# Recurrent heads with sample rows in four groups of 32 partitions, two states to a group

### Which function is being tuned?

```python
o_inter = einsum('bihk,bhkv->bihv', qc * exp(b), s)
att     = einsum('bihk,bjhk->bhij', qc * exp(b - mid), kc * exp(mid - b))
o_intra = einsum('bhij,bjhv->bihv', where(mask, att, 0), vc)
s_new   = exp(b_last) * s + einsum('bjhk,bjhv->bhkv', kc * exp(b_last - b), vc)
```

### What does the change do?

The sample rows are laid out in four groups of 32 partitions. Group g belongs to samples 2g and 2g+1, whose 8 rows it holds four times: three copies in float32r (high, low or high) and the exact rows in its last 8 partitions. An update product now takes 32 rows, and four of them, one from each group of partitions and each into its own bank, follow one another with one wait ahead of them and one signal behind. `k3m` holds two masked copies of the keys in place of eight. The even samples are updated first, then the odd ones, and the states are stored and loaded in that order. The samples' attention is made with eight products of 32 columns in place of two; what uses it (values, denominators) takes all 128 rows in place of 32. The setup makes the masks for this.

```diff
@@ setup: masks (GpSimd) and the sums of a wide mask (VectorE)
+            pool.memset(core.pmask[:], 1.0)
+            pool.memset(core.pseg[:], 1.0)
+            pool.memset(pairw[:], 1.0)
...
+                for i in (1, 2):
+                    st.then_wait(dve.tensor_tensor(pairw[:, :, 0], pairw[:, :, 0], pairw[:, :, i], ALU.add))
+                for q in range(1, 4):
+                    st.then_wait(dve.tensor_tensor(pairw[:, 0, 0], pairw[:, 0, 0], pairw[:, q, 0], ALU.add))
+                dve.tensor_copy(core.pair[:], pairw[:, 0, 0])
@@ heads
-        v3, k3m = sb("v3", [96, DV], F32R), sb("k3m", [96, NB, DK], F32R)
+        v3, k3m = sb("v3", [P, DV], F32R), sb("k3m", [P, 2, DK], F32R)
...
+        ORDER = tuple(range(0, NB, 2)) + tuple(range(1, NB, 2))
...
-            for b in range(NB):
-                pool_wait(pool, s["upd_done"], H * UPD + (2 * b + 2 + 4))
+            for b in ORDER:
+                pool_wait(pool, s["upd_done"], H * UPD + (8 * (b % 2) + 4 + b // 2 + 1 + 4))
@@ attention of the samples
+        def sample_att(pe, keys, queries):
+            for kt in range(2):
+                for g in range(4):
+                    c = S0 + PAIR * g - 3 * PAIR
+                    i = pe.matmul(B[4][TS * g:TS * g + TS, 384:416], keys[:, kt, c:c + TS], queries[:, kt], start=kt == 0, stop=kt == 1)
+            return i
...
-                for kt in range(2):
-                    i = pe.matmul(B[4][96:128, 384:416], Ek[:, kt, S0:T], DD[:, kt, G_QI + S0:G_QI + T],
-                                  start=kt == 0, stop=kt == 1)
-                i.then_inc(s["att"], 1)
+                sample_att(pe, Ek[:], DD[:, :, G_QI + S0:G_QI + T]).then_inc(s["att"], 1)
...
-                mm(B[4][:, S0:T], core.ones[96:128, :], att[96:128, 384:416], start=False, stop=False)
+                mm(B[4][:, S0:T], core.ones[:], att[:, 384:416], start=False, stop=False)
...
-                mm(bk[:, S0:T], vs[96:128, c], att[96:128, 384:416], start=False, stop=False)
+                mm(bk[:, S0:T], vs[:, c], att[:, 384:416], start=False, stop=False)
@@ state updates on TensorE
-            for i in range(i0, i1):
-                b, kt = i // 2, i % 2
-                pe.wait_ge(s["upd_done"], H * UPD + (i + 1))
-                pe.matmul(B[4 + i % 4][:, :], k3m[:, b, kt * P:(kt + 1) * P], v3[:], start=True, stop=True
-                          ).then_inc(s["upd"], 1)
+            for n in range(-(-i0 // 4), -(-i1 // 4)):
+                half, kt = n // 2, n % 2
+                pe.wait_ge(s["upd_done"], H * UPD + (4 * n + 4))
+                for g in range(4):
+                    rows = slice(TS * g, TS * g + TS)
+                    i = pe.matmul(B[4 + g][:, :], k3m[rows, half, kt * P:(kt + 1) * P], v3[rows, :], start=True, stop=True)
+                i.then_inc(s["upd"], 1)
@@ rows on ScalarE and VectorE
-                act.activation(v3[:], B[7][0:96, :], ACT.Copy)
-                act.activation(vs[96:128], B[7][96:128, :], ACT.Copy).then_inc(s["v_rows"], 1)
+                act.activation(v3[:], B[7][:, :], ACT.Copy)
+                act.activation(vs[:], B[7][:, :], ACT.Copy).then_inc(s["v_rows"], 1)
...
-                dve.tensor_tensor(k3m[:], B[6][0:96, 0:DK].unsqueeze(1).broadcast_to([96, NB, DK]),
-                                  core.seg[0:96].unsqueeze(2).broadcast_to([96, NB, DK]), ALU.mult).then_inc(s["k_rows"], 1)
+                dve.tensor_tensor(k3m[:], B[6][:, 0:DK].unsqueeze(1).broadcast_to([P, 2, DK]),
+                                  core.pair[:].unsqueeze(2).broadcast_to([P, 2, DK]), ALU.mult).then_inc(s["k_rows"], 1)
@@ state updates on VectorE
-            for i in range(i0, i1):
-                b, kt = i // 2, i % 2
-                dve.wait_ge(s["upd"], H * UPD + (i + 1))
-                dve.scalar_tensor_tensor(state[:, b, kt], state[:, b, kt], dec[:, kt, b:b + 1], B[4 + i % 4][:, :],
-                                         ALU.mult, ALU.add).then_inc(s["upd_done"], 1)
+            for n in range(-(-i0 // 4), -(-i1 // 4)):
+                half, kt = n // 2, n % 2
+                dve.wait_ge(s["upd"], H * (UPD // 4) + (n + 1))
+                for g in range(4):
+                    b = 2 * g + half
+                    dve.scalar_tensor_tensor(state[:, b, kt], state[:, b, kt], dec[:, kt, b:b + 1], B[4 + g][:, :],
+                                             ALU.mult, ALU.add).then_inc(s["upd_done"], 1)
```

More of the change, by code:

```diff
@@ L34 @@
 TS = NB * TD
+PAIR = 2 * TD
 T = TP + TS
@@ L92, in __init__ @@
         self.seg = sb("seg", [P, NB])
+        self.pmask, self.pseg, self.pair = sb("placed_mask", [P, TS]), sb("placed_seg", [P, NB]), sb("pair_of_batch", [P, 2])
         self.fold = sb("fold", [P, TS])
@@ L308, in setup @@
         segw = sb("seg_wide", [P, 4, NB])
+        pairw = sb("pair_wide", [P, 4, 3, 2])
         sq, var, r, t1 = sb("su_sq", [P, 4, T]), sb("su_var", [P, T]), sb("su_r", [P, T]), sb("su_t", [P, T])
@@ L356, in _ @@
             pool.affine_select(out=sg, in_=sg, compare_op=ALU.is_ge, fill=0.0, base=0,
-                               pattern=[[-TS, 4], [-TD, NB]], channel_multiplier=1).then_inc(msteps, 1)
+                               pattern=[[-TS, 4], [-TD, NB]], channel_multiplier=1)
+            pm, pg = (x.rearrange("p (g h t) -> p g h t", g=4, h=2) for x in (core.pmask[:], core.pseg[:]))
+            pool.affine_select(out=pm, in_=pm, compare_op=ALU.is_ge, fill=0.0, base=-3 * PAIR,
+                               pattern=[[-TS, 4], [-TD, 2], [0, TD]], channel_multiplier=1)
+            pool.affine_select(out=pg, in_=pg, compare_op=ALU.is_ge, fill=0.0, base=-3 * PAIR,
+                               pattern=[[-TS, 4], [-TD, 2], [0, 1]], channel_multiplier=1)
+            pool.affine_select(out=pairw[:], in_=pairw[:], compare_op=ALU.is_ge, fill=0.0, base=0,
+                               pattern=[[-TS, 4], [-PAIR, 3], [-TD, 2]], channel_multiplier=1).then_inc(msteps, 1)
             pool.wait_ge(msteps, 3)
@@ L361, in _ @@
             pool.affine_select(out=sg, in_=sg, compare_op=ALU.is_ge, fill=0.0, base=TD - 1,
-                               pattern=[[TS, 4], [TD, NB]], channel_multiplier=-1).then_inc(made, 1)
+                               pattern=[[TS, 4], [TD, NB]], channel_multiplier=-1)
+            pool.affine_select(out=pm, in_=pm, compare_op=ALU.is_ge, fill=0.0, base=3 * PAIR,
+                               pattern=[[TS, 4], [TD, 2], [1, TD]], channel_multiplier=-1)
+            pool.affine_select(out=pg, in_=pg, compare_op=ALU.is_ge, fill=0.0, base=3 * PAIR + TD - 1,
+                               pattern=[[TS, 4], [TD, 2], [0, 1]], channel_multiplier=-1)
+            pool.affine_select(out=pairw[:], in_=pairw[:], compare_op=ALU.is_ge, fill=0.0, base=TD - 1,
+                               pattern=[[TS, 4], [PAIR, 3], [TD, 2]], channel_multiplier=-1).then_inc(made, 1)
             for src, slot, row in plan[6:]:
@@ L565, in vector @@
             dve.tensor_copy(apad[:, 0:TP], a[:, 0:TP])
-            dve.tensor_copy(apad[:, 352:384], a[:, S0:T])
+            dve.tensor_copy(apad[:, 256:384].rearrange("p (g i s) -> p g i s", g=4, i=4)[:, :, 3], a[:, S0:T].rearrange("p (g s) -> p g s", s=PAIR))
             st.then_wait(dve.tensor_copy(am[:], a[:]))
@@ L594, in vector, with placed, plain @@
             dve.sem_inc(self.done, 1)
+def placed(ap):
+    return ap.rearrange("p n (g i s) -> p n g i s", g=4, i=4)
+def plain(ap):
+    return ap.rearrange("p n (g s) -> p n g s", s=PAIR)
 G_QI, G_QR, G_QE, G_KI, G_KF, G_N = 0, T, T + 192, T + 224, T + 608, 2 * T + 608
@@ L619, in ab_mixers @@
         Dm = att
-        v3, k3m = sb("v3", [96, DV], F32R), sb("k3m", [96, NB, DK], F32R)
+        v3, k3m = sb("v3", [P, DV], F32R), sb("k3m", [P, 2, DK], F32R)
+        vs, kfull = sb("v_samples", [P, DV]), sb("k_samples", [P, DK])
         room = sb("few_rows", [P, 1024])
-        vs, kfull = room[:, 0:DV], room[:, DV:DV + DK]
         tailr, nout, npr = room[0:27, 0:512], room[0:NB, 512:768], room[0:1, 768:1024]
@@ L813, in t_att @@
                                   start=kt == 0, stop=kt == 1)
-                for kt in range(2):
-                    i = pe.matmul(B[4][96:128, 384:416], Ek[:, kt, S0:T], DD[:, kt, G_QI + S0:G_QI + T],
-                                  start=kt == 0, stop=kt == 1)
-                i.then_inc(s["att"], 1)
+                sample_att(pe, Ek[:], DD[:, :, G_QI + S0:G_QI + T]).then_inc(s["att"], 1)
             else:
                 qv, kv = DD[:, :, 0:T], DD[:, :, T:2 * T]
-                for row, n, c0, c1, i0, i1, j0 in ((0, 128, 0, 256, 0, 256, 0), (0, 128, 256, 384, 128, 256, 128),
-                                                   (96, 32, 384, 416, S0, T, S0)):
+                for c0, c1, i0, i1, j0 in ((0, 256, 0, 256, 0), (256, 384, 128, 256, 128)):
                     for kt in range(2):
-                        i = pe.matmul(B[4][row:row + n, c0:c1], kv[:, kt, j0:j0 + n], qv[:, kt, i0:i1],
```

(29 more changed lines are left out.)

### What did one profiled run look like?

One profiled execution on the slowest core, in us unless ns is written; L12 is line 12 of the kernel. 1 busy time (PEld: TensorE's weight loads), 2 busy tenths in 40 slices (PEclk: granted clock), 3 DMA queues, 4 the chain that ended last, 5 costly groups with the idle time before them and its releaser, 6 DMA issues. The chain is left out here.

```text
span 2154.4 us, 40601 instructions
## 1 busy us (share of the span) xinstructions
PE 2052.2 (95%) x14991; PEld 1922.2 (89%) x14991; DVE 1441.7 (67%) x2666; ACT 1013.7 (47%) x1541; POOL 281.6 (13%) x425
## 2 busy tenths in 40 slices
PE   5999999999999999999999699999999999989997
PEld 4898989998989999898999689989888888888997
DVE  7553747565649475685655668887888788885543
ACT  4444444443444344343243436557465564564444
POOL 1010202010101102020100021121211312201000
PEclk9899999999999999999999899999999999999998
DMA  5484858585947759496875376675665766666852
GB/s 151 138 273 122 277 150 305 153 292 152 294 121 229 227 168 291 127 310 210 294 250 189 95 210 185 181 213 172 212 194 173 214 188 202 204 219 199 275 185 84
DMA packets 337138, 437.65 MB, mean 203 GB/s; under 512 B 17624, under 2 KB 296664, under 8 KB 335532
## 3 DMA queue, kind: packets, MB, share of 16 engines
q1 hardware_dynamic: 298316, 297.67, 45.8%
q0 software_dynamic: 38448, 137.76, 18.9%
q10 hardware_dynamic: 224, 0.05, 0.0%
HBM read 355.35 MB, written 80.06 MB: 202 GB/s over the span
## 5 line engine op out<-in xcount | busy, mean ns | idle before, releaser
L145 PE MATMUL bank<-xn_hi,w_hi 128*128 128x288 f32 x3584 | 1079.0, 301 | 13.8 <-ACT ssd_z L2226 5.2
L146 PE MATMUL bank<-xn_lo,w_hi 128*128 128x288 f32 x3584 | 1060.2, 296 | 0.0
L147 PE MATMUL bank<-xn_hi,w_lo 128*128 128x288 f32 x3584 | 1057.8, 295 | 0.0
L132 DVE TENSOR_TENSOR w_lo<-w_raw,w_hi 128x1024 fp32r<-128x1024 f32 x512 | 623.8, 1224 | 583.7 <-ACT w_hi L126 574.4
L126 ACT ACTIVATE w_hi<-w_raw 128x1024 fp32r<-128x1024 f32 x512 | 540.6, 1059 | 898.7 <-PE bank L147 800.1
L145 PEld LDWEIGHTS bank<-xn_hi,w_hi 128*128 128x128 f32 x3584 | 675.7, 189 | 40.5 <-issue 20.5
L146 PEld LDWEIGHTS bank<-xn_lo,w_hi 128*128 128x128 f32 x3584 | 676.8, 189 | 6.0
L147 PEld LDWEIGHTS bank<-xn_hi,w_lo 128*128 128x128 f32 x3584 | 677.4, 189 | 0.0
L1303 DVE SCALAR_TENSOR_TENSOR state<-state,decay,bank 128x512 f32<-128x512 f32 x128 | 92.2, 742 | 0.0
L1976 POOL DMA_DIRECT2D out_ssm_s<-ssd_state x64 | 48.2, 759 | 297.1 <-DVE ssd_state L2414 235.9
L2248 ACT ACTIVATE ssd_state<-ssd_state,ssd_we 128x128 f32<-128x128 f32 x256 | 82.5, 414 | 0.0
(11 more groups left out here) (466 smaller groups left out, 2304.8 us busy)
## 6 DMA issues: line engine op xcount, KB each, us to landing
w_raw<-in_w_in_ab SPq DMA_DIRECT2D x224, 512.0 KB, 4.0
w_raw<-in_w_in_c SPq DMA_DIRECT2D x128, 512.0 KB, 4.3
w_raw<-in_w_out_ab SPq DMA_DIRECT2D x64, 512.0 KB, 4.6
w_raw<-in_w_out_c SPq DMA_DIRECT2D x64, 512.0 KB, 4.1
state<-in_state_gla POOLq DMA_DIRECT2D x32, 512.0 KB, 10.0
out_gla_s<-state POOLq DMA_DIRECT2D x32, 512.0 KB, 4.4
state<-in_state_mlstm_c POOLq DMA_DIRECT2D x32, 512.0 KB, 11.4
out_mc_s<-state POOLq DMA_DIRECT2D x32, 512.0 KB, 5.2
```

What stands on the lines that cost most here:

```text
L132: dve.tensor_tensor(core.w_lo[:, j], core.w_raw[:, j % RAW], core.w_hi[:, j].bitcast(F32), ALU.subtract).then_inc(ws["split"], 1)
L145: pe.matmul(banks[m][:, 0:T], core.w_hi[:, j, kk, col], hi[:, k], start=f, stop=False)
L146: pe.matmul(banks[m][:, 0:T], core.w_hi[:, j, kk, col], lo[:, k], start=False, stop=False)
L147: ins = pe.matmul(banks[m][:, 0:T], core.w_lo[:, j, kk, col], hi[:, k], start=False, stop=e)
```

### What were the times without the change?

| | before |
|---|---|
| time, median of three | 2157.36 us |
| profiled execution, span | 2154.4 us |
| the profiled execution's own time | not listed apart; the three timed runs are 2154.17, 2157.36 and 2159.16 us |
| TensorE products, busy | 2052.2 us, 95% |
| VectorE busy | 1441.7 us, 67% |
| ScalarE busy | 1013.7 us, 47% |
| granted TensorE clock, by the slices of the page | 8 or 9 tenths and more in every one |
| one of VectorE's 128 state updates (L1303), mean | 742 ns |
| one split of a weight unit on VectorE (L132), mean | 1224 ns |

### What was predicted before the run?

TensorE was taken to bound the first layer: 2157 us less 12 for updates, less 3 for the values' products, plus 3 for attention products and setup masks gave 2145 us, range 2134 to 2157.

### What happened to the run time?

New time over old: 1.0077, so slower.

The changed kernel takes 2173.2 us (median of four, 2171.67 to 2175.58) against 2156.2 us for the kernel before (now the median of four): 1.0077 times as long, 95% interval 1.0065 to 1.0089. It is 17 us slower.

A forecast was written before the change was run, and what follows sets the result against it.

The forecast's parts named there:

- what TensorE saves in the mLSTM heads is saved in time: First layer, mLSTM heads: TensorE streams without a gap and sets the time, so its savings there shorten the kernel in full.
- the burst of updates may stop TensorE behind GLA heads: 16 GLA groups: four-bank wait and VectorE's burst cost 1 us more each; without overlap about 2173 us; slower: chance 0.08.
- The 15.5 us that the prediction gave for this wait: Behind GLA heads, before the change: TensorE already waits 15.5 us for VectorE's updates.
- half of the saving behind GLA heads turn into waiting: Update products behind GLA heads: about half of their 8 us saving becomes more waiting for VectorE, leaving 12 us in all.
- four 32-row products side by side cost 0.45 us in place of 0.96: Update products: four on different row groups overlap, saving 0.5 us in each of 32 groups, 16 us.
- the values' products gain 0.1 us each: Values' product: 128 rows take 0.24 us against 0.34 us for 32 rows, 28 to 32 times, 3 us gained.
- The eight attention products of the samples: Samples' attention: six more products a head cost about 2 us.
- The setup's 1 us for masks: Setup: VectorE's small mask sums cost 1 us.

### Why the change made the kernel slower, and the prediction was wrong

**The main cause.** The change does each four state updates at the first of their steps. Behind an mLSTM head, which takes 32 units of weights, the last states are then complete behind unit 28 and not 31, four stores and eight loads of 512 KB go out in one stretch, and the weights of the next units come late, the third of them by 6.8 us. VectorE's copy of the convolution's tail (27 rows, out of a bank that TensorE needs next) stands in program order behind the split of weights four units ahead, and TensorE waits for that copy: it stood idle for 6.8 and 7.8 us, and then ran for 6.0 and 4.5 us at the lower clock level (0.51 from 720 to 726 us). An mLSTM head took 133.6 to 134.0 us in place of 126.9. With those eight loads alone held back until they started 11.7 us ahead of the wait in place of 18.7 us, the kernel took 2150.3 us instead of 2173.2, heads took 124.1 us and the stall was gone; with every group of updates moved to the last of its steps it took 2139.2 us. Moving only VectorE's copy and the transposes that it reads ahead of most of the split took 2155.1 us, with weights as late as before. Late bytes and the place of that copy are both needed for the stall.

**Step: "what TensorE saves in the mLSTM heads is saved in time".** This is the step that failed. It looked at TensorE's stream, which had no gap before, and took for granted that the transfers of the states would stay where they were. They hang on VectorE's updates, and the change moves these. The old trace already had what was needed: the eight loads started right behind the last update and 11.5 us ahead of the value copies, and three units of 3.4 us (less some 2 us, since the loads now stand behind four stores' issue and not one's) moved them to 18.7 us. Nothing in the sum stood for this.

**Step: "the burst of updates may stop TensorE behind GLA heads" (given as the way to a slower kernel, at 2173 us).** That sentence hit the number and not the cause. It put 16 us on GLA heads and took the overlap away. The overlap is there. The products' wait for VectorE's updates grew by 11 us (5.2 to 16.1), about as much as the cheaper products of these four heads save, and a GLA head took 100.05 us against 100.5. The 15.5 us that the prediction gave for this wait counted most waits twice, at the weight load and at the product; and where it let half of the saving behind GLA heads turn into waiting, the early groups turned nearly all of it. What the early groups cost there, beside late ones, is 6 us: with late groups behind GLA heads only, a GLA head took 98.0 us and the kernel 2167.4 us. The loss behind mLSTM heads was not in the prediction at all, so the hit at 2173 us was luck.

**Step: "four 32-row products side by side cost 0.45 us in place of 0.96".** The overlap was right, the size was not: 0.63 us, so 10 us in 32 groups and not 16. (The prediction compared the reading of the states with 0.21 us for 512 columns, which its rows do not show; they read 0.24 us, and the overlap stands by that too.) A single 32-row product between the projections costs the same 0.63 us against 0.24 us for a 96-row one, and with the new layout but one product at a time the kernel took 2176.2 us, though its loads started as late as before. So going to a group of rows and back costs TensorE about 0.4 us each time, whether one product stands in between or four. The Trainium skill, TensorEngine Tiling (Array Packing), Key Properties, states that a change of tiling mode drains the engine and that tiles work independently. This case agrees with both: some 0.4 us are lost around a float32r product between full ones, and four such products take no longer than one; that the 0.4 us are the drain is not shown apart.

**Step: "the values' products gain 0.1 us each".** They gained 0.31 us (a block of them took 1.10 us in place of 1.41), because the 32-row product between full ones had paid for going to a group of rows and back too; the prediction read its two records without what they cost their neighbours. The denominators' product gained 0.29 us in each mLSTM head in the same way. The eight attention products of the samples, put at 2 us, show as 0.1 us a head or less. The setup's 1 us for masks was right (the wait at its second transposes grew from 1.2 to 2.3 us).

**The sum without the stall.** 10 us from updates, 10 from values, 1 from denominators, less 1 for the setup make 20 us, or 2136 us from the 2156 us of the kernel before. With every group of updates at the last of its steps the kernel took 2139.2 us, and with the last GLA head's updates spread as well 2134.3 us. The prediction's gain was 12 us: it had 6 us too much for the updates and 7 us too little for the values, two errors that cancelled, and it took off 4 us for waiting, which this later order mostly avoids, and 2 us for attention products, which do not show. The early groups then took back 34 us.

**What stays open.** Of the 34 us between early and late groups, 23 came back with the loads held and 6 lie behind GLA heads; the other 5 us are not accounted for. Why the kernel before loses 9 us when only its stores go out by four is not explained by any wait in its mLSTM heads. The changed kernel's stalls beside the last head (3.6 us twice, for the output projection's low parts) were gone with the loads' later start; their own chain was not followed.

### What carries over to other kernels?

When work is regrouped, ask what each instruction that moves sets free: here TensorE's cheaper products were worth 20 us, the early place of the groups took 34 us back (2173 against 2139 us), and 23 of these came back by holding eight loads alone. Look for places where a small operation of a helper engine stands behind its work for later units and the main engine waits on it; here the units split ahead were of no use there, and late weights became a stall of 6.8 us. Put products on a group of rows next to each other, or leave them at full height.

### What did the runs show of the hardware?

A 32-row product between 128-row ones costs 0.63 us for 512 columns in float32r, whether it is one or four on different groups of rows; a 96-row one costs 0.24 us, alone or in a row of four. So 32 rows are not cheaper than 96, but 2.6 times as dear when alone, and four together 0.16 us each. The same holds for small ones: raising a 32-row, 32-column product to 128 rows saved 0.3 us each time. The reading of the states, on groups of columns, has the same 0.09 us ahead of it: in the kernel before it starts 0.21 us behind the product ahead of it (978.04 to 978.25 us), where those products follow one another each 0.11 us. In idle times of 6.8 and 7.8 us the granted clock fell to its lower level, and TensorE then ran at it for 6.0 and 4.5 us, so a stall costs more than its length: the two heads with 6.8 and 7.8 us of waiting took 9.5 and 9.9 us more than the 124.1 us of a head without a stall.
